# A planned hybrid attention layer on eight cores: new load order, first tile scaled in halves, new plan of the engines' work

## The edit

The transfers are issued in another order: the identity matrix first, then x.0, x.1, x.2 and chunk SM, the small tensors behind x.3; x.8 ahead of x.7. The first tile is scaled in two halves of 512 columns, and its transposes wait for each half by itself. The three strings are new. The counts of warm matmuls are equal (72 in all, 16 of them ahead of ORDER); 24 stood in ORDER ahead of the first tile's transposes and 32 between them and the first product, now 28 and 28. VectorE takes the high half of KC before, GpSimd after; QI1 goes from VectorE to ScalarE, QB0 and QB1 from ScalarE to VectorE, KS from VectorE to ScalarE; the low part of QB1 goes from VectorE to GpSimd, and O3 from GpSimd (both parts) to VectorE. In ATTENTION `tv` stands 7 times instead of 10, `dscale` 15 times as before, `pscale` 16 instead of 15, `ascale` once instead of twice.

```diff
 ORDER = """
-scale.0 root.0 warm.4 scale.1 spread warm.8 sq.0 sq.1 warm.12 x.0 warm.4 scale.2 warm.4 warm.8 sq.2 x.1 high.act.SM
-root.1 low.dve.SM.0 warm.4 low.dve.SM.1 root.2 warm.12 x.2 root.3 root.4 sq.3 root.5 rt.sm.0 sq.4 rt.sm.1 sm.0 sq.5
-scale.3 scale.4 sm.1 x.3 scale.5 high.act.QI0 gains sq.6 low.dve.QI0.0 sm.2 low.dve.QI0.1 x.4 root.6 root.7 norm.sm.0
-x.5 sq.7 scale.6 scale.7 norm.sm.1 rt.sm.2 qi.0 high.dve.QI1 sm.3 x.6 low.dve.QI1.0 norm.sm.2 norm.sm.3 sm.4 sq.8
-low.dve.QI1.1 scale.8 xv.7 sm.5 tr.sm.1 rt.sm.3 high.dve.KC norm.sm.4 root.8 rt.sm.4 qi.1 norm.sm.5 x.8 tr.qi.0
-rt.sm.5 tr.sm.0 sm.6 tr.sm.5 low.pool.KC.0 tr.sm.4 low.pool.KC.1 norm.sm.6 sm.7 tr.sm.3 low.pool.KC.2 rt.sm.6 tr.sm.2
-norm.sm.7 tr.sm.6 tr.qi.1 kc.0 tr.sm.7 rest.kc.0 sigmoid high.dve.KS score.0 score.1 out.kc.0 pos low.pool.KC.3
-score.2 low.dve.KS.0 score.3 kc.1 score.4 score.5 score.6 out.kc.1 score.7 high.act.QB0 out.kc.2 search bit.30
-low.dve.KS.1 drop.30 low.dve.QB0.0 low.dve.QB0.1 out.kc.3 kc.2 kc.3 trial.30 bit.29 rt.sm.7 drop.29 qb.0 trial.29 ks.0
...
+scale.0 spread warm.12 sq.0 sq.1 warm.4 root.0 sq.2 warm.4 root.1 root.2 gains root.3 scale.1 root.4 warm.8 xv.0
+root.5 rt.sm.0 warm.12 high.act.SM scale.2 low.dve.SM.0 warm.4 rt.sm.1 warm.4 low.dve.SM.1 root.6 warm.8 x.1 sq.3
+scale.3 xv.2 sq.4 scale.4 sq.5 sm.0 sm.1 x.3 high.act.QI0 scale.5 norm.sm.0 sm.2 low.dve.QI0.0 sq.6 low.dve.QI0.1 x.4
+scale.6 xv.5 norm.sm.1 qi.0 sq.7 scale.7 sq.8 sm.3 x.6 tr.qi.0 scale.8 norm.sm.2 sm.4 x.7 tr.sm.2 high.act.QI1 rt.sm.2
+sm.5 low.dve.QI1.0 xv.8 root.7 norm.sm.3 low.dve.QI1.1 norm.sm.4 tr.sm.0 sm.6 tr.sm.4 tr.sm.3 rt.sm.3 sigmoid
+norm.sm.5 norm.sm.6 qi.1 sm.7 tr.sm.6 root.8 tr.sm.5 tr.sm.1 kc.0 norm.sm.7 tr.sm.7 tr.qi.1 rest.kc.0 score.0 score.1
+high.dve.QB0 out.kc.0 score.2 high.act.KS score.3 kc.1 score.4 score.5 low.dve.KS.0 score.6 rt.sm.4 low.pool.KC.0
+low.dve.KS.1 out.kc.1 low.pool.KC.1 score.7 search low.pool.KC.2 bit.30 out.kc.2 low.dve.QB0.0 kc.2 kc.3 drop.30
+rt.sm.5 trial.30 bit.29 drop.29 ks.0 rt.sm.6 low.dve.QB0.1 low.pool.KC.3 rt.sm.7 trial.29 out.kc.3 bit.28 drop.28
...
 LOADS = """
-x.0 eye small x.1 x.2 c.SM x.3 x.4 x.5 c.QI0 x.6 x.7 c.QI1 causal cmp_small x.8 c.KC c.QB0 c.KS cmp_weights c.QB1
+eye x.0 x.1 x.2 c.SM x.3 small x.4 x.5 c.QI0 x.6 x.8 x.7 c.QI1 c.KC c.QB0 causal c.KS cmp_weights c.QB1 cmp_small
...

@@ ATTENTION @@
-qk.0 qk.1 qk.2 dscale.0 pscale.1 qk.3 qk.4 dscale.2 high.dve.O0 low.pool.O0.0 low.pool.O0.1 low.pool.O0.2 qk.5
-low.pool.O0.3 pscale.4 dscale.3 t.0 qk.6 pscale.5 t.1 qk.7 select.1 pv.0 pscale.7 t.2 high.act.O1 low.pool.O1.0 t.3
-qk.8 low.pool.O1.1 pv.1 tv.4 dscale.6 pv.2 qk.9 t.5 pscale.8 select.2 t.6 qk.10 low.pool.O1.2 pv.3 pv.4 t.7 select.3
-t.8 qk.11 pv.5 pv.6 pv.7 t.9 dscale.9 t.10 select.4 pscale.11 pv.8 low.pool.O1.3 qk.12 qk.13 qk.14 t.11 pscale.13
-dscale.10 t.12 qk.15 qk.16 qk.17 pv.9 select.5 pscale.12 dscale.14 low.pool.O2.0 pv.10 pv.11 pv.12 dscale.15 t.13
-qk.18 qk.19 tv.14 t.15 select.6 qk.20 pv.13 pscale.18 pv.14 qk.21 tv.16 pscale.16 pscale.21 t.17 dscale.17 qk.22 pv.15
-pv.16 dscale.20 low.pool.O2.1 dscale.19 pv.17 tv.18 pscale.22 qk.23 qk.24 low.pool.O2.2 tv.19 qk.25 t.20 qk.26 t.21
-pscale.23 dscale.24 qk.27 dscale.25 pv.18 low.pool.O2.3 pscale.27 pv.19 pv.20 pv.21 t.22 tv.23 ascale.26 low.pool.O3.0
-qk.28 low.pool.O3.1 tv.24 low.pool.O3.2 qk.29 tv.25 pscale.28 tv.26 pv.22 pv.23 y.1 pv.24 pv.25 ylow.1 pv.26 t.27 t.28
-ascale.29 qk.30 qk.31 dscale.30 t.29 outb.0 outb.1 tv.30 pv.27 pv.28 pv.29 t.31 dscale.31 y.0 t.32 pv.30 ylow.0 pv.31
-pv.32 low.pool.O3.3
+qk.0 qk.1 dscale.0 qk.2 qk.3 pscale.1 qk.4 dscale.2 high.dve.O0 qk.5 t.0 low.pool.O0.0 pscale.4 qk.6 dscale.3 t.1 qk.7
+t.2 pv.0 select.1 low.pool.O0.1 t.3 low.pool.O0.2 pv.1 pv.2 high.act.O1 low.pool.O0.3 pscale.5 pscale.7 tv.4 qk.8 qk.9
+dscale.6 pv.3 t.5 t.6 select.2 qk.10 low.pool.O1.0 pv.4 low.pool.O1.1 t.7 t.8 select.3 qk.11 pv.5 pscale.8 pv.6 pv.7
+t.9 dscale.9 qk.12 pscale.11 select.4 low.pool.O1.2 qk.13 t.10 qk.14 dscale.10 pv.8 pv.9 low.pool.O1.3 pscale.12 t.11
+pscale.13 qk.15 select.5 t.12 qk.16 qk.17 pscale.14 pv.10 pv.11 low.pool.O2.0 t.13 dscale.15 qk.18 qk.19 t.14 qk.20
+dscale.16 pv.12 pv.13 pscale.17 qk.21 tv.15 pv.14 t.16 pscale.19 t.17 pscale.18 qk.22 pv.15 pv.16 dscale.21 select.6
+pv.17 t.18 t.19 pscale.22 low.pool.O2.1 qk.23 dscale.20 low.pool.O2.2 qk.24 qk.25 tv.20 ascale.24 qk.26 dscale.23
+tv.21 pscale.25 qk.27 pscale.26 pv.18 pv.19 pv.20 pv.21 t.22 t.23 qk.28 tv.24 tv.25 dscale.27 qk.29 t.26 pv.22
+low.pool.O2.3 y.1 pv.23 pv.24 pv.25 t.27 dscale.28 qk.30 ylow.1 high.dve.O3 t.28 qk.31 low.dve.O3.0 pscale.31 pv.26
+tv.29 low.dve.O3.1 outb.0 dscale.29 outb.1 t.30 pv.27 t.31 t.32 dscale.30 pv.28 pv.29 y.0 pv.30 ylow.0 pv.31 pv.32
@@ -1016,9 +1016,12 @@
                 if n == 0:
                     dve.wait_ge(s_gain_rows, 2)
                 dve.wait_ge(s_rx, n + 1)
-                t = x_in[n % N_XIN]
-                nc.vector.scalar_tensor_tensor(out=t, in0=t, scalar=ssx[:, n:n + 1], in1=g_bc, op0=ALU.mult,
-                                               op1=ALU.mult).then_inc(s_xs, 1)
+                for half in range(1 if n else 2):
+
+                    cols = slice(0, D) if n else slice(half * BANK, (half + 1) * BANK)
+                    t = x_in[n % N_XIN][:, cols]
+                    nc.vector.scalar_tensor_tensor(out=t, in0=t, scalar=ssx[:, n:n + 1], in1=g_bc[:, cols], op0=ALU.mult,
+                                                   op1=ALU.mult).then_inc(s_xs, 1)
 
             def high(c):
                 dve.wait_ge(s_w[slot_of[c]], chunk_arrived(c))
@@ -1271,8 +1274,8 @@
                 last.then_inc(s_tp, 1)
 
             def x_transpose(n):
-                pe.wait_ge(s_xs, n + 1)
                 for half in range(2):
+                    pe.wait_ge(s_xs, n + 2 if n else half + 1)
                     k = turn_of["x", n] + half
                     turn_free(pe, k)
                     for q in range(4):
```

More of the change, by code:

```diff
@@ L174 @@
-rt.sm.5 tr.sm.0 sm.6 tr.sm.5 low.pool.KC.0 tr.sm.4 low.pool.KC.1 norm.sm.6 sm.7 tr.sm.3 low.pool.KC.2 rt.sm.6 tr.sm.2
-norm.sm.7 tr.sm.6 tr.qi.1 kc.0 tr.sm.7 rest.kc.0 sigmoid high.dve.KS score.0 score.1 out.kc.0 pos low.pool.KC.3
-score.2 low.dve.KS.0 score.3 kc.1 score.4 score.5 score.6 out.kc.1 score.7 high.act.QB0 out.kc.2 search bit.30
-low.dve.KS.1 drop.30 low.dve.QB0.0 low.dve.QB0.1 out.kc.3 kc.2 kc.3 trial.30 bit.29 rt.sm.7 drop.29 qb.0 trial.29 ks.0
-bit.28 drop.28 up.0 norm.ks.0 norm.up.0 trial.28 bit.27 high.act.QB1 drop.27 cmp trial.27 bit.26 drop.26 trial.26
@@ new lines @@
+high.dve.QB0 out.kc.0 score.2 high.act.KS score.3 kc.1 score.4 score.5 low.dve.KS.0 score.6 rt.sm.4 low.pool.KC.0
+low.dve.KS.1 out.kc.1 low.pool.KC.1 score.7 search low.pool.KC.2 bit.30 out.kc.2 low.dve.QB0.0 kc.2 kc.3 drop.30
+rt.sm.5 trial.30 bit.29 drop.29 ks.0 rt.sm.6 low.dve.QB0.1 low.pool.KC.3 rt.sm.7 trial.29 out.kc.3 bit.28 drop.28
+trial.28 bit.27 up.0 high.dve.QB1 drop.27 norm.ks.0 trial.27 bit.26 drop.26 norm.up.0 trial.26 qb.0 bit.25 rt.up.0
+drop.25 trial.25 bit.24 drop.24 pos trial.24 ks.1 bit.23 cmp up.1 up.2 high.act.QA0 drop.23 low.dve.QA0.0 norm.ks.1
@@ new lines @@
+low.pool.QB1.0 trial.23 low.pool.QB1.1 low.pool.QB1.2 bit.22 qb.1 norm.up.1 add drop.22 ks.2 low.pool.QB1.3
+low.dve.QA0.1 trial.22 bit.21 norm.ks.2 drop.21 trial.21 rt.up.1 qa.0 bit.20 rows.qb.0 drop.20 trial.20 bit.19 gate.0
+drop.19 high.dve.QA1 trial.19 low.dve.QA1.0 rt.up.2 norm.up.2 bit.18 cmpout drop.18 up.3 tr.ks.0 low.dve.QA1.1
+trial.18 rt.up.3 high.dve.Z0 ks.3 up.4 rt.up.4 bit.17 low.pool.Z0.0 low.pool.Z0.1 low.pool.Z0.2 tr.up.0 drop.17
+norm.ks.3 norm.up.3 trial.17 ks.4 low.pool.Z0.3 qa.1 norm.ks.4 bit.16 drop.16 trial.16 norm.up.4 rt.up.5 bit.15
@@ new lines @@
+drop.15 tr.qb.0 tr.up.1 trial.15 bit.14 drop.14 tr.ks.1 ks.5 up.5 low.dve.Z1.0 low.dve.Z1.1 trial.14 rows.qb.1
+norm.ks.5 norm.up.5 high.act.Z1 bit.13 z.0 tr.kc.0 ks.6 tr.ks.2 drop.13 tr.up.2 up.6 rt.up.6 trial.13 low.dve.KW.0
+high.act.KW rt.up.7 low.dve.KW.1 rt.kw.0 norm.ks.6 rows.qa.0 bit.12 norm.up.6 drop.12 trial.12 bit.11 rt.kw.1 z.1
+rt.kw.2 drop.11 trial.11 ks.7 up.7 bit.10 drop.10 norm.ks.7 kw.0 norm.up.7 trial.10 bit.9 tr.qb.1 drop.9 trial.9 kw.1
+norm.kw.0 bit.8 drop.8 trial.8 high.act.Z2 kw.2 rows.qa.1 bit.7 drop.7 low.pool.Z2.0 low.pool.Z2.1 trial.7 bit.6
@@ L194 @@
+drop.6 trial.6 bit.5 norm.kw.1 kw.3 drop.5 rt.kw.3 trial.5 bit.4 drop.4 trial.4 bit.3 rt.kw.4 low.pool.Z2.2 tr.up.3
+rt.kw.5 norm.kw.2 kw.4 drop.3 high.act.Z3 tr.ks.3 trial.3 norm.kw.3 bit.2 kw.5 drop.2 low.pool.Z2.3 trial.2 tr.qa.0
+kw.6 norm.kw.4 norm.kw.5 tr.kw.0 low.pool.Z3.0 bit.1 drop.1 kw.7 tr.kw.1 rt.kw.6 norm.kw.6 trial.1 bit.0 drop.0
+trial.0 norm.kw.7 tr.qa.1 tr.z.0 z.2 rt.kw.7 tr.kw.2 low.pool.Z3.1 tr.kw.3 z.3 select.0 low.pool.Z3.2 low.pool.Z3.3
+tr.z.1
 """
 LOADS = """
-x.0 eye small x.1 x.2 c.SM x.3 x.4 x.5 c.QI0 x.6 x.7 c.QI1 causal cmp_small x.8 c.KC c.QB0 c.KS cmp_weights c.QB1
```

(1 more changed line is left out.)

## What the kernel has to compute

```python
h = rms_norm(x, norm_g)
proj = h @ w_in                       # 1024 x 3552, split into:
(q_a, c_kv, q_idx, k_idx, w_idx, z_a, q_b, k_cmp, v_cmp, k_slc, v_slc, k_win, v_win, g_b, z_b) = split(proj)
# A: an indexer picks 256 keys for each token, then softmax attention over them
score = sum_h(w_idx[h] * relu(q_idx[h] @ k_idx.T)); sel = top_k(causal(score), 256)
o_a = attention(rms_norm(q_a), k_a[sel], v_a[sel]) # k_a, v_a = rms_norm(c_kv) @ w_kv_up_a
# B: compressed blocks, chosen blocks and a window of 512, mixed by learned gates
o_b = gates[0] * o_compressed + gates[1] * o_selected + gates[2] * o_window
x = x + concat(o_a * silu(z_a), o_b * silu(z_b)) @ w_out
```

## The kernel as it stood

| what | before |
|---|---|
| time, median of 3 | 247.56 us |
| the profiled execution: its time / its span | 246.97 us / 245.2 us (core 4, cores 243.6 to 245.2) |
| granted TensorE clock, mean of a core | 0.986 to 1.000 |
| busy in the span: PE, DVE, ACT, POOL | 234.2 (96%), 195.1 (80%), 153.0 (62%), 113.8 us (46%) |
| chain that ended last | PE 53%, DVE 29%, ACT 9%, issue 5%, POOL 2% |
| DMA | 29.70 MB, mean 121 GB/s |

### One profiled run, no edit

One profiled execution on the slowest core, in us unless ns is written; L12 is line 12 of the kernel. 1 busy time (PEld: TensorE's weight loads), 2 busy tenths in 40 slices (PEclk: granted clock), 3 DMA queues, 4 the chain that ended last, 5 costly groups with the idle time before them and its releaser, 6 DMA issues.

```text
span 245.2 us, 5079 instructions; the slowest of 8 cores (243.6 to 245.2 us)
## 1 busy us (share of the span) xinstructions
PE 234.2 (96%) x1827; PEld 207.5 (85%) x1827; DVE 195.1 (80%) x391; ACT 153.0 (62%) x474; POOL 113.8 (46%) x150
## 2 busy tenths in 40 slices
PE   8999999999999999999999999999689899999985
PEld 3699999998778899999999999998466787669985
DVE  0368988833858999899999999999999999988332
ACT  3478966655838346975479865867768776486110
POOL 0314975680000001256673289785079846689400
PEclk9999999999999999999999999999889999999999
DMA  6999824136000474164055550499930001700002
GB/s 151 286 326 352 278 53 128 51 124 171 4 0 8 163 205 142 27 163 155 11 166 174 162 180 10 105 220 224 332 118 3 1 1 27 232 3 1 4 0 86
DMA packets 16555, 29.70 MB, mean 121 GB/s; under 512 B 1169, under 2 KB 13329, under 8 KB 15506
## 3 DMA queue, kind: packets, MB, share of 16 engines
q1 hardware_dynamic: 16528, 29.38, 41.8%
q10 hardware_dynamic: 2, 0.00, 0.0%
HBM read 28.86 MB, written 0.52 MB: 120 GB/s over the span
## 4 chain that ended last, share of the span: by engine, by line
PE 53%; DVE 29%; ACT 9%; issue 5%; POOL 2%; DVEq 0%; POOLq 0%; ACTq 0%
PE ps L1321 14%; DVE selmask L1082 11%; PE ps L1317 9%; PE ps L1495 5%; PE ps L1507 5%; DVE w_low L1032 5%; PE ps L1405 3%; PE ps L1445 3%; PE ps L1480 3%; PE ps L1365 2%; PE ps L1280 2%; ACT w_high L802 2%; DVE topk_state L1107 2%; DVE kw L1063 2%; PE ps L1452 2%
## 5 line engine op out<-in xcount | busy, mean ns | idle before, releaser
L1321 PE MATMUL ps<-w_high,ht_parts 128*128 128x256 f32 (+1 forms) x384 | 50.2, 283 | 0.0
L1321 PEld LDWEIGHTS ps<-w_high,ht_parts 128*128 128x128 f32 x384 | 46.8, 191 | 0.2
L1082 DVE TENSOR_SCALAR_CACHE_REDUCE selmask<-score,topk_state 128x1024 bf16<-128x1024 f32 x33 | 44.0, 1335 | 1.0
L724 POOL TENSOR_TENSOR w_low<-w_raw,w_high 128x512 fp32r<-128x512 f32 x28 | 37.4, 1334 | 7.8 <-DVE w_high L1025 6.1
L693 POOL TENSOR_SCALAR ssq<-ssq 128x1 f32<-128x1 f32 (+2 forms) x24 | 7.5, 313 | 61.9 <-ACT va L823 52.3
L1321 PE MATMUL ps<-w_low,ht_parts 128*128 128x256 f32 (+1 forms) x192 | 26.6, 281 | 0.3 <-DVE w_low L1032 0.2
L789 ACT ACTIVATE junk<-ps 128x64 bf16<-128x64 f32 (+2 forms) x74 | 17.1, 255 | 15.5 <-PE ps L1321 15.4
L1032 DVE TENSOR_TENSOR w_low<-w_raw,w_high 128x1024 fp32r<-128x1024 f32 (+1 forms) x20 | 23.7, 1215 | 1.4 <-ACT w_high L802 1.4
L1321 PEld LDWEIGHTS ps<-w_low,ht_parts 128*128 128x128 f32 x192 | 24.3, 192 | 0.6 <-DVE w_low L1032 0.6
L862 ACT ACTIVATE nat<-ps,ssq 128x64 f32<-128x64 f32 x48 | 12.1, 331 | 15.8 <-POOL ssq L694 12.4
L1321 PE MATMUL ps<-w_high,hq_parts 128*128 128x256 f32 (+1 forms) x160 | 21.9, 289 | 0.0
(11 more groups left out here) (198 smaller groups left out, 533.6 us busy)
## 6 DMA issues: line engine op xcount, KB each, us to landing
w_raw<-in_w_chunks SPq DMA_DIRECT2D x16, 1024.0 KB, 7.4
x_in<-in_x SPq DMA_DIRECT2D x8, 512.0 KB, 11.7
attention<-in_lines SPq DMA_DIRECT2D x8, 256.0 KB, 7.3
w<-in_w_cmp SPq DMA_DIRECT2D x1, 1024.0 KB, 5.6
wo_raw<-in_w_chunks SPq DMA_DIRECT2D x1, 1024.0 KB, 7.3
w_raw<-in_w_narrow SPq DMA_DIRECT2D x1, 896.0 KB, 10.4
attention<-in_lines SPq DMA_DIRECT2D x4, 192.0 KB, 7.0
x_in<-in_xq SPq DMA_DIRECT2D x1, 512.0 KB, 11.4
```

Of the source, the lines that this page charges most:

```text
L724: nc.gpsimd.tensor_tensor(lo.bitcast(F32R), raw, hi, ALU.subtract).then_inc(s_wlo_pool, 1)
L1082: then(nc.vector.tensor_scalar(selmask[:, :], score, at, start, op, ALU.add, accum_out=into))
L1321: last = mm(bank[:, 0:w.shape[1]], h.bitcast(F32R), w, start=begin, stop=end)
```

## Timing with the edit

The edit saved 0.76% of the run time.

The kernel takes 245.69 us (median of 4 runs, 245.43 to 245.73) against 247.61 us before in the same session: a ratio of 0.9924 with a 95% interval of 0.9910 to 0.9939, or 1.9 us less (1.5 to 2.2). Some executions of every kernel here fall into a slower state, in which the cores of a die show a lower granted clock; all ratios leave these out, the medians do not.

What follows compares the result with a forecast made beforehand. It took TensorE's own queue as the bound at the start, TensorE as nearly full from 80 to 172 us, and VectorE as heavily loaded from 180 to 220. Sum: 247.56 - 0.2 - 0.8 = 246.6 us, range 244.8 to 248.9.

Steps and rivals of the forecast that it cites:

- its term of 0.2: Projection stage, up to the attention passage: 0.2 us less, from TensorE's 0.24 us wait for the first weights' low part.
- its 0.8: Attention passage and stage: 0.8 us less in the sum, from an estimated 0.7 to 1.0 us reaching the end.
- The first tile has 2 us to spare: Start: halved scaling saves up to 0.64 us where 2 us are spare, so the first product stays near 18.9 us.
- The earlier first weights can give the 0.24 us: First product: earlier weights of SM can remove TensorE's 0.24 us wait for their low part.
- Up to 172 us there is little to win: First product to 172 us: little gain, as TensorE is busy 91.37 of 92 us from 80 us, its work unchanged.
- At the passage into attention there is more to win: From 172 us: TensorE idles 2.19 us up to 180 and 3.02 us from 180 to 220, leaving room to gain.
- Three copies fewer on VectorE bring 0.7 to 1.0 us: Attention: three copies leave VectorE, 2.1 us in all; a third to a half, 0.7 to 1.0 us, reaches the end.
- the way to 249.1 us: Slower case: GpSimd delays roots for the last SM tiles, or attention order meets TensorE's waits badly; either costs about 2.5 us.

## Looking back

### Why the prediction was right in its number and wrong in part of its reasons

The prediction was 246.6 us, faster, and the kernel measured 245.69 us: the direction held and the time lies in the range of 244.8 to 248.9, with a gain of 1.9 us where 1.0 was named. That the sum came within 0.9 us owes something to luck: the projection stage gave about 1 us more than its term of 0.2, and on the slower cores the attention stage gave less than its 0.8.

The main cause of the outcome is the new order of the projection stage (ORDER). With it alone, old transfers and old attention order, the kernel was 0.8 us faster (ratio 0.9968, 0.9955 to 0.9980), and the time from the first product to the first logits fell from 152.0 to 150.9 us on every core. The new attention order alone gave 0.4 us (ratio 0.9984, 0.9974 to 0.9993). The new transfers and the halved first tile alone gave none (ratio 1.0015, 1.0004 to 1.0025): six cores kept their 152.0 to 152.1 us, and two lost 0.4 to 0.5 us, to a late GpSimd step that waits for tensors which that load order issues late.

Step by step:

- The first tile has 2 us to spare, and the first product starts where it did: right. It started at 17.6 to 18.9 us on the eight cores before and at 17.5 to 18.8 after. TensorE works through 64 warm matmuls and 24 transposes ahead of it in both, and the first of those transposes even came 0.4 us later.
- The earlier first weights can give the 0.24 us for which TensorE waited for their low part: the wait went, but not through the earlier weights. With transfers and halves alone it was still 0.24 us; with the new order and the old transfers it was gone. The new order lets VectorE split the first chunk ahead of the second tile's low part, and ScalarE make its high part at 14.37 us, ahead of the second tile, instead of 17.08.
- Up to 172 us there is little to win, as TensorE is busy 91.37 of the 92 us from 80 us on: this is the step that failed. It was mis-sized: 0.2 us were given to the whole stage, all of it for the wait at the first weights, and it got 0.9 to 1.2 us shorter, core by core. The error is in reading busy as full. On core 1 the stage of 152.00 us showed 150.74 us busy, and the new one of 150.81 us showed 149.45, with the same matmuls and the same 142.1 us of weight loads: the drawn busy time held the loss. It sat mostly behind short groups, such as two transposes with 0.69 us to the next start where 0.22 would do: from start to start the stage's 120 transposes take 12.7 us in the kernel before and 11.6 us in the kernel after, and 11.6 us as well with the new projection order alone. The Trainium skill, page "Perfetto Trace Analysis", section "Identifying the Most-Contended Engine", says that matmul busy time is a poor measure because matmuls are pipelined, and points to the weight loads' busy share; this trace agrees, with 142.1 of 152.0 us or 93% beside a busy share of 99%.
- At the passage into attention there is more to win: right, and 0.6 us of it came: VectorE enters with 1.87 us of older work behind it and not 2.44, and TensorE's wait for the first row maxima fell from 1.63 to 1.05 us. But it came from the projection order, of which nothing was expected: with the old attention order behind the new projection order the wait was 1.05 us too, and seven of eight cores needed 73.4 to 73.6 us from the first logits to the end, before 74.0 to 74.4.
- Three copies fewer on VectorE bring 0.7 to 1.0 us, a third to a half of their 2.1 us: the size of the gain of the attention order was about right on a core whose clock did not fall longer (74.0 to 74.4 us became 73.3 to 73.5 with it alone), its mechanism was not. The copies that the change takes away come to 1.9 us, as one of them is of 256 columns (6.0 us of copies before, 4.1 after on core 1). Taking three copies, 1.8 us, from VectorE in the kernel before, and changing nothing else, gave 0.2 us with an interval that reaches zero (ratio 0.9992, 0.9983 to 1.0001). They run at 205 to 211 us, and from 205 to 235 us TensorE waits for nobody. VectorE was busy 38.29 of the 40 us from 180 to 220, yet what TensorE waited for was single results that came late, at other moments. Which of the moved words shortens those waits was not tried one by one.
- GpSimd holds back the roots, or the attention order meets waits badly, the way to 249.1 us: neither came, and the 2.5 us that either was to cost had been worked out from no row. With GpSimd making both parts of KC, TensorE shows no idle time from 19 to 60 us on core 1, 41.00 of 41 us busy, before 40.77; the stage as a whole got shorter.

Not all of the gain reached the time. From the first logits to the end the kernel after has two kinds of cores: four need 72.7 to 72.8 us, where all needed 74.0 to 74.4 before, and four need 73.9 to 74.0. On the first kind the two orders simply add up: the projection order alone brought 74.0 to 74.4 us down to 73.5 to 73.9, the attention order alone to 73.3 to 73.5, both to 72.7 to 72.8. The time is that of the slowest of eight. In slices of 2 us of the kernel after, core 0 (74.0 us) and then core 1 (72.7 us):

```profile
174.00:176.00 2.00, 1.53 (x5) 1.16 (x4) 1.96 (x11) 1.62 (x7) 1.20 (x1) 0.50 1.18 356
176.00:178.00 2.00, 2.00 (x9) 1.70 (x8) 1.97 (x3) 0.51 (x2) 0.75 (x1) 0.50 0.95 307
178.00:180.00 2.00, 2.00 (x9) 1.81 (x8) 1.66 (x7) 1.80 (x4) 1.89 (x3) 0.50 0.18 74
```

```profile
174.00:176.00 2.00, 1.50 (x6) 1.13 (x4) 1.96 (x10) 1.62 (x7) 1.09 (x1) 0.58 1.13 347
176.00:178.00 2.00, 2.00 (x10) 1.67 (x9) 1.97 (x3) 0.63 (x2) 0.74 (x2) 0.57 0.98 291
178.00:180.00 2.00, 1.52 (x12) 1.24 (x11) 1.96 (x8) 1.69 (x4) 1.89 (x3) 1.00 0.16 66
```

Core 0 runs at half the clock (0.50, 1.2 GHz) through all three slices, core 1 is back at 2.4 GHz from 178 us on. On core 5, the last to end, the clock fell later (0.50 from 176 to 178, 0.68 from 178 to 180), and at 184.3 us TensorE waited 0.98 us for ScalarE's copy of a tile, where core 1 waited 0.16; what ties the two together was not tried. Counted from the first logits of each, cores 0 and 5 are both 1.2 us behind core 1 from 14 us on, and stay so to the end. In the kernel before two cores were as long at the lower clock as core 0 here, and it cost them 0.1 to 0.4 us (74.3 and 74.4 against 74.0 to 74.2), while core 2, at 1.00 throughout, needed 74.1 us. The likely reason is that TensorE waited for other engines behind that stretch anyway: core 5 of the kernel before is 0.9 us behind core 2 at 13 to 17 us after the first logits and 0.2 us from 19 us on. That the clock is what parts the two kinds of cores is read from the rows, and one more run bears it out: with one chunk's low part moved from GpSimd to VectorE, which delayed the projection stage by 12 us or more and left the attention order as it is, no core stayed at the lower clock through three slices, and all eight needed 72.7 to 72.8 us. No run changed the clock alone.

The parts make 1.4 of the 1.9 us: 1.0 us for all but the attention order (interval 0.7 to 1.4) and 0.4 us for that order alone (0.2 to 0.6), against 1.5 to 2.2 for the whole. The intervals cover the difference. Core by core, the stage to the first logits gives 0.9 to 1.2 us and the attention stage 1.2 to 1.7 us on the four quick cores, but only 0.0 to 0.6 on the other four, so how much of it is seen hangs on the slowest core of each execution.

### What to carry to other kernels

A TensorE that shows 99% busy can still lose a per cent to waits between short groups: compare the start of each group with that of the next, and the weight loads' busy time with the stage, before calling it full. Where each engine works off a fixed list, as here, ask who waits for an engine before taking load off it: moving three copies off VectorE at a place where nobody waited for it gave next to nothing, while another order with equal matmuls gave 1.1 us. On eight cores read each stage core by core, as the slowest one keeps the gain from the others.

### What the runs showed of the hardware

The granted clock of TensorE falls in the attention stage at moments that differ between cores with the same program. In the kernel with the new ORDER alone, core 0 idled 1.29 us of 188 to 190 us and ran at 0.50 to 0.70 for the next 4 us, core 1 idled 0.79 us in the same slice and stayed at 1.00. Core 0 had also been at 0.50 for longer before, from 174 to 180 us. Each of the two stretches cost it about 1 us against core 1; from the first logits to the end the one took 75.6 us and the other 73.6.

The cores are drawn apart at the start too. The 32 warm matmuls that begin at 6.7 us took 6.31 us on core 4 of the kernel before and 4.94 us on core 0, this row of its timeline:

```profile
6.71 4.94 PE L1405 MATMUL ps<-junk 128*128 128x256 bf16 x32
```

From 9 to 11 us core 4 did 12 matmuls and core 0 did 19, with the granted clock shown as 1.00 on both. The 1.4 us between their first products (18.93 and 17.56 us) are still there at the first logits (171.00 and 169.56 us), and the cores end 1.6 us apart (245.2 and 243.6). So a delay of the first matmuls came through 226 us undiminished. The Trainium skill, page "TensorE: Matmul & The Clock Gate", section "Part 1: The HAM clock gate", says that the array starts at 1.2 GHz until activity releases it, and that the moment of release varies from start to start; the pace of these rows agrees, the granted clock that is shown for them does not.
